# Residual rows kept on chip through the experts, with nine weight slots in place of ten

## The chip, the cores and the metric

The kernel runs on one core of a Trainium2 chip. Its engines are TensorE (PE, matrix products), VectorE (DVE), ScalarE (ACT), GpSimd (POOL) and SyncE (SP, which issues transfers). The metric is the time of one execution on the device, in microseconds; each version is run several times, and the median counts.

## What is computed

One step of a decoder layer on 520 tokens (512 of a prompt, 8 that each continue a sequence of their own), in float32, with 1024 values a token. A mixing part (a state-space scan and a gated MLP over positions) ends in an output projection that is added to the input: the residual rows, x2. Then comes a mixture of 32 experts. Each token takes the best of four groups of eight experts, and the best two experts of it:

```
x = x + mix @ p['w_out']
x = x + _moe(_rmsnorm(x, p['norm2_g']), p)

for e in range(N_EXPERTS):
    a = t @ p['w_gate'][e]
    u = t @ p['w_up'][e]
    out = out + combine[:, e:e + 1] * ((jax.nn.silu(a) * u) @ p['w_down'][e])
```

The result is normalised a last time and written out. An expert's gate and up matrices are 1024 x 512 and its down matrix is 512 x 1024, so an expert has 6 MiB of weights and all have 192 MiB. They are read once.

## The kernel before

**Tokens.** The 520 tokens stand in five tiles of rows, four of 128 and one of 8 (`NT`, `ROWS`). The output projection works through them in the order 0, 4, 1, 2, 3 (`ORDER`). DVE adds each finished tile to the input rows (line 1014), which gives x2; ACT and PE make the normalised rows hn2, which ACT stores in device memory, and the router's logits. DVE then sorts the tokens to the experts.

**Experts.** An expert's first 64 tokens are one tile. POOL gathers their hn2 rows from device memory (line 1278), PE turns them, computes gate and up (`gate_up`), ACT and DVE make the hidden values, PE turns them and applies the down matrix (`down`), and POOL scatters the output rows to `y2_d` (line 1283). The steps of neighbouring tiles overlap: the down product of tile s − 1 follows the gate and up of tile s (`tile_step` of PE, line 1678). Where more than 64 tokens chose an expert, a loop computes further tiles (`further`, line 1646) with the same weights before the ordinary tile; such a loop needs the expert's down matrix at once. The outputs of the last two experts stay on chip.

**Weights.** An array of 128 x 4096 values (2 MiB) is a unit. An expert has three: two for gate and up (its number j is 0 or 1; each has one half of the rows of both matrices) and one for down (j = 2). `UNITS` (line 275) lists the 96 units in the order of use: gate and up of expert e, then down of expert e − 1. The ring has `NSLOT` = 10 slots of one unit each, and unit q lies in slot q mod 10. Slots 6 and 7 hold weights of the mixing part before. SyncE alone issues the loads, and it does so in order (line 373 on): units 0 to 5 once the mixing part has left their place, unit 6 when the output projection is done with its weights, units 7 and 8 when the logits and the stores of hn2 are done. From unit 10 on a load waits until PE has used the unit that held the slot:

```
for q in range(NSLOT, 3 * NE):
    e_old, j_old = UNITS[q - NSLOT]
    if j_old == 0:
        sp.wait_ge(gu_half, e_old + 1)
    elif j_old == 1:
        sp.wait_ge(gu_ps, e_old + 1)
    else:
        sp.wait_ge(dn_ps, e_old + 1)
    load(q)
```

`gu_half` counts first halves of gate and up, `gu_ps` whole ones, `dn_ps` down products.

**Residual rows.** x2 lies in words 36864 to 41983 of a partition of the array `mem`, and slot 9 of the ring covers words 36864 to 40959. So x2 must leave before unit 9 comes. SyncE stores each tile to `x2_d` as soon as DVE has added it (`store_x2`, line 361), and unit 9 waits for these stores and for the first gather (lines 390 to 392). Behind the last weights SyncE reads the rows back (`residual`, line 407): two tiles after tile 29 is done, three among the reads of the expert outputs from `y2_d`. DVE adds the two outputs of each token to its residual row (`add_rows`, line 1174), for which it waits until the three transfers of its tile, 16 counts each, have landed. PE adds the outputs of the last two experts, ACT and DVE normalise, and SyncE writes the result.

Of the kernel before, what the change touches and what calls it, by code (L numbers as in the profile page):

```python
# [7 lines left out]
D = 1024  # L8
DS = 512
NP_, NS = 512, 8  # L10
NTOK = NP_ + NS
NT = 5
ROWS = [128, 128, 128, 128, NS]
# [10 lines left out]
DE = 512  # L24
C = 64
NX = 2 * NTOK // C
NSLOT, UNIT = 10, 4096
FRONT_SLOTS = 6
ARENA = FRONT_SLOTS * UNIT
EPS = 1e-6  # L30
# [10 lines left out]
def build(nc, a, o):  # L41
    f32, i32, bf16 = mybir.dt.float32, mybir.dt.int32, mybir.dt.bfloat16
    ALU, ACT, AX = mybir.AluOpType, mybir.ActivationFunctionType, mybir.AxisListType
    ctx = ExitStack()
    with ctx:
# [3 lines left out]
        def sem(name):  # L49
            return ctx.enter_context(nc.semaphore(name))  # L50


        hn2_d = nc.dram_tensor("hn2_d", (NTOK, D), f32, kind="Internal").ap()
        x2_d = nc.dram_tensor("x2_d", (NTOK, D), f32, kind="Internal").ap()
        y2_d = nc.dram_tensor("y2_d", (2 * NTOK, D), f32, kind="Internal").ap()


# [19 lines left out]
        def view(at, *shape):  # L77
            return at_word(ARENA + at, *shape)
# [59 lines left out]
        x2 = view(12288, NT, D)  # L138
# [24 lines left out]
        def as_bf16(v):  # L163
# [80 lines left out]
        o_ps, o_ev, o_sc = sem("o_ps"), sem("o_ev"), sem("o_sc")  # L244
# [11 lines left out]
        xg_in = [sem(f"xg_in{u}") for u in range(2)]  # L256
# [1 line left out]
        xgT_ps, xgT_ev, gu_ps, sg_rdy, h_done, hT_ps, hT_ev, dn_ps, y0_ev, y1_ev = map(  # L258
            sem, "xgT_ps xgT_ev gu_ps sg_rdy h_done hT_ps hT_ev dn_ps y0_ev y1_ev".split())
        y_in = [sem(f"y_in{t}") for t in range(NT)]  # L260
        x2_out, zero_out, tokens_rdy, cw3_rdy, cw_ps, picks_rdy, rest_out, y_last = map(
            sem, "x2_out zero_out tokens_rdy cw3_rdy cw_ps picks_rdy rest_out y_last".split())
        f_acc, f_ps, f_sum, f_sq, f_rt, f_done, f_out = map(sem, "f_acc f_ps f_sum f_sq f_rt f_done f_out".split())

        block = ctx.enter_context(nc.Block())
# [3 lines left out]
        ORDER = (0, 4, 1, 2, 3)  # L269
        LAST_ORDER = (0, 1, 2, 4, 3)  # L270
# [17 lines left out]
        def as8(s):  # L288
            return ring[:, s, :].rearrange("p (k n) -> p k n", k=KD)
# [8 lines left out]
        def xsrc(t):  # L298
            return (a["x_prompt"][0, t * 128:(t + 1) * 128, :] if t < 4
                    else a["x_sample"].rearrange("b l d -> (b l) d"))  # L300
# [25 lines left out]
        @block.sync  # L326
        def _(sp):
            def unit(s, src):
                sp.dma_start(src[0], src[1]).then_inc(w_full[s], 16)

            for k in range(KD):
                sp.dma_start(xTg[:, k, :], a["x_T"][k]).then_inc(in_k[IN_GROUP[k]], 16)
                sp.dma_start(as8(6)[:, k, :], a["w_vb"][k]).then_inc(in_k[IN_GROUP[k]], 16)
            for t in range(NT):
                sp.dma_start(x2[0:ROWS[t], t, :], xsrc(t)).then_inc(x_in[t // 3], 16)
            unit(7, (ring[:, 7, :], a["w_xa"]))
            sp.wait_ge(vbp_ps, 1)
            unit(6, (ring[:, 6, :], a["w_ga"]))
            sp.wait_ge(xa_ps, 4)
            unit(7, (ring[:, 7, :], a["w_ub"]))  # L340
            sp.wait_ge(ga_ps, 4)
            unit(6, (ring[:, 6, :], a["w_out"][1]))
            sp.wait_ge(vbn, NT)
            sp.dma_start(o[6].rearrange("o b l n -> (o b l) n"), vbs[0:NS]).then_inc(st_out, 16)
            sp.wait_ge(hout_rdy, 1)
            for r in range(2):
                sp.dma_start(o[2 + r], hfin[:, r]).then_inc(st_out, 16)
                sp.dma_start(o[4 + r], hnew[:, r]).then_inc(st_out, 16)
            sp.wait_ge(consts, 5)
            sp.dma_start(y2_d[0:1024, :].rearrange("(a p) n -> p a n", p=128), zeros.unsqueeze(1).to_broadcast([128, 8, D])).then_inc(zero_out, 16)  # L350
            sp.dma_start(y2_d[1024:2 * NTOK, :], zeros[0:2 * NTOK - 1024]).then_inc(zero_out, 16)
            sp.wait_ge(ub_ps, 4)
            unit(7, (ring[:, 7, :], a["w_out"][0]))

            def load(q):

                e, j = UNITS[q]
                s = q % NSLOT
                unit(s, (ring[:, s, :], w_dn[e] if j == 2 else w_gu[2 * e + j]))

            def store_x2(n):

                t = ORDER[n]
                sp.wait_ge(o_ev, n + 1)
                sp.dma_start(x2_d[t * 128:t * 128 + ROWS[t], :], x2[0:ROWS[t], t, :]).then_inc(x2_out, 16)

            sp.wait_ge(s_ev, NH)
            sp.dma_start(g2, a["norm2_g"]).then_inc(rest_in, 16)
            sp.dma_start(brb[:, 0:NG], a["b_router_group"].to_broadcast([128, NG])).then_inc(rest_in, 16)
            sp.dma_start(brb[:, NG:], a["b_router_expert"].to_broadcast([128, NE])).then_inc(rest_in, 16)  # L370
            sp.wait_ge(mixb_rdy, 4)
            sp.dma_start(wr, a["w_router"]).then_inc(rest_in, 16)
            sp.wait_ge(y_ps, 4)
            for q in range(3):
                load(q)
            sp.wait_ge(ya_rdy, 1)
            for q in range(3, 6):
                load(q)
            for n in range(NT - 1):
                store_x2(n)  # L380
            sp.wait_ge(wo_used, 1)
            load(6)
            store_x2(NT - 1)
            sp.wait_ge(o_ps, NT)
            sp.wait_ge(lg_ps, NT)
            load(7)
            sp.wait_ge(hn2_out[0], 48)
            sp.wait_ge(hn2_out[1], 32)
            load(8)
            sp.wait_ge(x2_out, 16 * NT)  # L390
            sp.wait_ge(xg_in[0], 16)
            load(9)

            for q in range(NSLOT, 3 * NE):
                e_old, j_old = UNITS[q - NSLOT]
# [8 lines that stand above are left out]
            sp.dma_start(gfb, a["final_norm_g"].unsqueeze(0).to_broadcast([128, D])).then_inc(rest_in, 16)  # L404
            sp.wait_ge(gu_ps, NE - 2)
            sp.wait_ge(dn_ps, NE - 2)
            def residual(t):
                sp.dma_start(x2[0:ROWS[t], t, :], x2_d[t * 128:t * 128 + ROWS[t], :]).then_inc(y_in[t], 16)

            for t in LAST_ORDER[0:2]:  # L410
                residual(t)
            sp.wait_ge(rest_out, 1)
            for u in range(2):
                sp.wait_ge(y_out[u], 16 * (NE // 2 - 1))
            for n, t in enumerate(LAST_ORDER):
                if n >= 2:
                    residual(t)
                for c in range(2):
                    r0 = c * NTOK + t * 128
                    sp.dma_start(yin[0:ROWS[t], 2 * t + c, :], y2_d[r0:r0 + ROWS[t], :]).then_inc(y_in[t], 16)  # L420
            for n, t in enumerate(LAST_ORDER):
                sp.wait_ge(f_done, n + 1)
                dst = o[0][0, t * 128:(t + 1) * 128, :] if t < 4 else o[1].rearrange("b l d -> (b l) d")
                sp.dma_start(dst, x2[0:ROWS[t], t, :]).then_inc(f_out, 16)
            sp.wait_ge(f_out, 16 * NT)
# [262 lines left out]
        def _(dve):  # L688
# [3 lines left out]
            def link(ins):  # L692

                steps[0] += 1
                ins.then_inc(dve_step, 1)
                dve.wait_ge(dve_step, steps[0])
# [476 lines left out]

            def add_rows(t):
                r = ROWS[t]
                dve.wait_ge(y_in[t], 48)
                for j in range(2):
                    ins = V.scalar_tensor_tensor(x2[0:r, t, :], yin[0:r, 2 * t + j, :], cw[0:r, j, t:t + 1], x2[0:r, t, :],
                                                 ALU.mult, ALU.add)
                    if j == 0:  # L1180
                        link(ins)
                ins.then_inc(f_acc, 1)

            for t in LAST_ORDER:
                add_rows(t)
# [636 lines left out]
```

## Time and profile before

| | |
|---|---|
| median of 3 runs | 763.13 us (761.92 to 764.74) |
| the profiled execution, its own time | 763.51 us |
| its span in the profile | 761.8 us |
| PE busy | 664.8 us (87% of the span) |
| DVE, ACT, POOL busy | 276.1, 160.5, 89.2 us |
| moved by the DMA engines | 246.55 MB |
| mean granted clock of PE | 0.965 of full speed |

Times in the profile count from the start of the span. A line number such as L1363 is that of the instruction in the kernel, or of the helper that issues it: L1363 is every matrix product, L1368 every transposition, L329 every load of a weight unit. Busy times are of instructions; the instruction that issues a transfer is short, and the transfer goes on behind it. For issues there is a second figure, the time from the issue to the landing of the data. In square brackets behind a row stands how long its engine was idle before it, and what ended that.

### The profile page before, as it was taken

How to read it: one execution, taken by the hardware profiler on the slowest of the kernel's cores; microseconds unless marked ns; L12 is line 12 of the kernel's file. 1: busy time of each engine (PE TensorE's matmuls, PEld its weight loads, DVE VectorE, ACT ScalarE, POOL GpSimd, SP SyncE). 2: the span in 40 equal slices, each digit the busy share in tenths (PEclk: the TensorE clock that was granted, in tenths of full speed). 3: DMA queues.
4: the chain of work that ended last, by engine and by line, in shares of the span. 5: the costliest groups of instructions: out<-in, count | busy, mean ns of one | idle time of the engine just before them, and what ended most of it. 6: DMA issues, size and time to landing. Idle time of an engine off the chain costs nothing.

```text
span 761.8 us, 9517 instructions
## 1 busy us (share of the span) xinstructions
PE 664.8 (87%) x3300; PEld 324.0 (43%) x3300; DVE 276.1 (36%) x564; ACT 160.5 (21%) x314; POOL 89.2 (12%) x161
## 2 busy tenths in 40 slices
PE   8999989999997899995899997777778777878895
PEld 4488878854556433331233332222222222323331
DVE  7798995394476311211112111111111111112047
ACT  3687410321513011110011110101000101001023
POOL 4100000000001112121021221111211111121000
PEclk9999999999997999999999999999999989999998
DMA  9422016479247899999999999999999999999992
GB/s 330 194 111 112 1 31 279 147 296 401 88 165 287 319 406 407 404 388 384 431 416 391 405 414 398 418 397 405 409 397 395 412 415 413 405 394 413 422 334 114
DMA packets 29574, 246.55 MB, mean 324 GB/s; under 512 B 6578, under 2 KB 7090, under 8 KB 16592
## 3 DMA queue, kind: packets, MB, share of 16 engines
q1 hardware_dynamic: 22784, 233.95, 76.4%
q0 software_dynamic: 5280, 8.20, 3.3%
q10 hardware_dynamic: 1456, 3.62, 1.3%
q8 instruction: 42, 0.69, 0.4%
q14 instruction: 12, 0.10, 0.0%
HBM read 235.65 MB, written 19.20 MB: 335 GB/s over the span
## 4 chain that ended last, share of the span: by engine, by line
PE 50%; DMA 31%; DVE 11%; ACT 3%; issue 2%; another core or an unknown queue 1%; SPq 0%; ACTq 0%; DVEq 0%
PE psA L1363 27%; DMA mem<-in_w_gu 25%; PE psB L1363 22%; DVE mem L699 5%; DMA mem<-in_w_down 5%; DVE mem L923 1%; DMA mem<-in_w_vb 1%; ACT front_c L632 1%; PE psA L1368 1%; DVE mem L838 1%; ACT mem L640 1%; DVE mem L850 1%; DVE mem L880 0%; ACT mem L682 0%
## 5 line engine op out<-in xcount | busy, mean ns | idle before, releaser
L1363 PE MATMUL psA<-mem 128*64 128x512 f32 (+8 forms) x1380 | 318.4, 525 | 32.7 <-DMA mem<-in_w_down 12.8
L1363 PE MATMUL psB<-mem 128*64 128x512 f32 (+6 forms) x1242 | 277.0, 544 | 42.1 <-DMA mem<-in_w_gu 22.5
L1363 PEld LDWEIGHTS psA<-mem 128*64 128x64 f32 (+4 forms) x1380 | 149.0, 155 | 183.2 <-issue 141.1
L1363 PEld LDWEIGHTS psB<-mem 128*64 128x64 f32 (+2 forms) x1242 | 114.7, 155 | 186.1 <-issue 135.6
L699 DVE TENSOR_TENSOR mem<-mem 128x512 f32<-128x512 f32 (+21 forms) x124 | 68.0, 565 | 24.2 <-ACT mem L546 19.6
L1283 POOL DMA_INDIRECT y_d<-front_c,mem x30 | 27.5, 916 | 288.5 <-DVE front_c L1088 288.5
L1116 DVE TENSOR_TENSOR front_c<-front_c,psB 64x512 f32<-64x512 f32 x15 | 10.4, 690 | 133.3 <-ACT front_c L632 133.3
L1116 DVE TENSOR_TENSOR front_c<-front_c,psA 64x512 f32<-64x512 f32 x15 | 10.3, 690 | 113.1 <-ACT front_c L632 113.1
L1278 POOL DMA_INDIRECT mem<-hn_d,mem x34 | 33.3, 979 | 96.8 <-DVE mem L1048 69.2
L632 ACT ACTIVATE front_c<-psB 64x512 f32<-64x512 f32 x15 | 8.8, 588 | 127.7 <-PE psB L1363 127.7
L632 ACT ACTIVATE front_c<-psA 64x512 f32<-64x512 f32 x15 | 8.8, 588 | 116.3 <-PE psA L1363 116.3
L1088 DVE COPY front_c<-psA 64x512 f32<-64x512 f32 x15 | 10.4, 693 | 59.7 <-PE psA L1363 59.7
L1088 DVE COPY front_c<-psB 64x512 f32<-64x512 f32 x15 | 10.4, 693 | 47.3 <-PE psB L1363 47.3
L643 ACT ACTIVATE front_c<-psA 64x512 f32<-64x512 f32 x15 | 8.9, 591 | 75.1 <-PE psA L1363 75.1
L1368 PE MATMUL psA<-ident,mem 64*128 64x64 f32 (+2 forms) x200 | 18.7, 236 | 5.9 <-DMA mem<-hn_d,mem 4.6
L643 ACT ACTIVATE front_c<-psB 64x512 f32<-64x512 f32 x15 | 8.9, 591 | 64.6 <-PE psB L1363 64.6
L1368 PEld LDWEIGHTS psA<-ident,mem 64*128 64x128 f32 (+2 forms) x200 | 16.1, 139 | 9.8 <-issue 7.1
L1363 PE MATMUL psB<-ident 128*128 128x128 f32 x80 | 14.8, 364 | 3.4 <-POOL mem L1229 2.0
L699 DVE TENSOR_TENSOR mem<-psB,mem 128x512 f32<-128x512 f32 (+2 forms) x23 | 15.0, 707 | 3.1 <-PE psB L1363 3.1
L699 DVE TENSOR_TENSOR mem<-psA,tiny 128x512 f32<-128x512 f32 x18 | 12.4, 692 | 10.0 <-PE psA L1368 8.1
L1363 PEld LDWEIGHTS psB<-ident 128*128 128x128 f32 x80 | 14.0, 273 | 3.6 <-POOL mem L1229 2.0
L1368 PE MATMUL psB<-ident,mem 64*128 64x64 f32 (+1 forms) x152 | 13.6, 229 | 1.5 <-DVE mem L1103 1.5
(235 smaller groups left out, 377.6 us busy)
## 6 DMA issues: line engine op xcount, KB each, us to landing
mem<-in_w_gu SPq DMA_DIRECT2D x64, 2048.0 KB, 38.5
mem<-in_w_down SPq DMA_DIRECT2D x32, 2048.0 KB, 47.3
mem<-in_w_out SPq DMA_DIRECT2D x2, 2048.0 KB, 8.8
y_d<-mem SPq DMA_DIRECT2D x1, 4096.0 KB, 11.8
mem<-y_d SPq DMA_DIRECT2D x8, 512.0 KB, 8.4
mem<-in_x_T SPq DMA_DIRECT2D x8, 260.0 KB, 8.7
mem<-in_w_vb SPq DMA_DIRECT2D x8, 256.0 KB, 9.0
mem<-in_x_prompt SPq DMA_DIRECT2D x4, 512.0 KB, 11.1
```

The lines of the kernel that those rows point to most:

```text
L632: A(sg[64:128, u, :], ps[0:64, 1, :], ACT.Silu).then_inc(sg_rdy, 1)
L640: A(hT[:, u, :, :], ps[:, 2, 0:256].rearrange("p (k c) -> p k c", k=4), ACT.Copy).then_inc(hT_ev, 1)
L643: A(yst[0:C, u, 0:512], ps[0:64, 3, :], ACT.Copy).then_inc(y0_ev, 1)
L699: return V.tensor_tensor(out, x, y, op)
L838: V.tensor_copy(*u_copy(ql, e, 1))
L850: ins = V.scalar_tensor_tensor(v[:, hs], v[:, hs], st[0:r, 44 + 4 * t + h:45 + 4 * t + h], gmg[0:r, hs], ALU.mult, ALU.mult)
L1088: V.tensor_copy(yst[0:C, u, 512:1024], (psA, psB)[u][64:128, 3, :]).then_inc(y1_ev, 1)
L1116: V.tensor_tensor(hh[0:64, u, :], sg[64:128, u, :], ps[64:128, 1, :], ALU.mult).then_inc(h_done, 1)
L1278: return G.indirect_dma_start(out=dst, out_offset=None, in_=hn2_d[:, :], in_offset=bass.IndirectOffsetOnAxis(ap=rows_ap, axis=0), bounds_c ...
L1283: return G.indirect_dma_start(out=y2_d[:, :], out_offset=bass.IndirectOffsetOnAxis(ap=rows_ap, axis=0), in_=src, in_offset=None, bounds_ch ...
L1363: return nc.tensor.matmul(out, lhsT, rhs, start=start, stop=stop, skip_group_check=True)
L1368: return nc.tensor.transpose(out, in_, ident[b0:b0 + p, b0:b0 + p])
```

## The change

The array x2 stays in its place. The ring has nine slots, and the ninth ends where x2 begins. The tensor `x2_d`, its five stores, its five reads and its semaphore go. Unit q lies in slot q mod 9, and units from 9 on wait for PE to be done with unit q − 9; unit 9 thus waits for the first half of tile 0's gate and up, in place of the stores and the first gather. DVE's additions wait for two transfers a tile.

```diff
-NSLOT, UNIT = 10, 4096
+NSLOT, UNIT = 9, 4096
...
-        x2_d = nc.dram_tensor("x2_d", (NTOK, D), f32, kind="Internal").ap()
...
-            def store_x2(n):
-
-                t = ORDER[n]
-                sp.wait_ge(o_ev, n + 1)
-                sp.dma_start(x2_d[t * 128:t * 128 + ROWS[t], :], x2[0:ROWS[t], t, :]).then_inc(x2_out, 16)
-
...
             for q in range(3, 6):
                 load(q)
-            for n in range(NT - 1):
-                store_x2(n)
             sp.wait_ge(wo_used, 1)
             load(6)
-            store_x2(NT - 1)
             sp.wait_ge(o_ps, NT)
             sp.wait_ge(lg_ps, NT)
             load(7)
             sp.wait_ge(hn2_out[0], 48)
             sp.wait_ge(hn2_out[1], 32)
             load(8)
-            sp.wait_ge(x2_out, 16 * NT)
-            sp.wait_ge(xg_in[0], 16)
-            load(9)
...
-            def residual(t):
-                sp.dma_start(x2[0:ROWS[t], t, :], x2_d[t * 128:t * 128 + ROWS[t], :]).then_inc(y_in[t], 16)
-
-            for t in LAST_ORDER[0:2]:
-                residual(t)
             sp.wait_ge(rest_out, 1)
             for u in range(2):
                 sp.wait_ge(y_out[u], 16 * (NE // 2 - 1))
-            for n, t in enumerate(LAST_ORDER):
-                if n >= 2:
-                    residual(t)
+            for t in LAST_ORDER:
                 for c in range(2):
                     r0 = c * NTOK + t * 128
                     sp.dma_start(yin[0:ROWS[t], 2 * t + c, :], y2_d[r0:r0 + ROWS[t], :]).then_inc(y_in[t], 16)
...
-                dve.wait_ge(y_in[t], 48)
+                dve.wait_ge(y_in[t], 32)
```

## Rows read from the trace of the kernel before

**Rows 1.** The page: the chain that ended last, by engine.
```profile
PE 50%; DMA 31%; DVE 11%; ACT 3%; issue 2%; another core or an unknown queue 1%; SPq 0%; ACTq 0%; DVEq 0%
```

**Rows 2.** Windows: width, busy PE, PEld, DVE, ACT, POOL, clock, DMA share, GB/s.
```profile
190.00:219.00 29.00, 28.80 (x134) 16.52 (x132) 15.67 (x62) 14.03 (x21) 0.00 (x0) 1.00 0.22 83
246.00:257.00 11.00, 10.31 (x72) 6.46 (x72) 5.20 (x26) 0.00 (x0) 1.29 (x3) 0.94 0.67 221
260.00:720.00 460.00, 385.95 (x1914) 140.12 (x1916) 67.63 (x100) 49.28 (x95) 70.75 (x123) 0.96 1.01 406
```

**Rows 3.** Waits of PE: waiter <- awaited: us in total, times, longest.
```profile
PE psB L1363 <- DMA mem<-in_w_gu: 22.5, 14, 2.6
```

**Rows 4.** Timeline of PE, tiles 7 and 8: start, us, instruction, count, idle before.
```profile
329.04 10.52 PE L1363 MATMUL psB<-mem 128*64 128x512 f32 x48 [0.20 <-ACT mem L640]
...
340.65 3.65 PE L1363 MATMUL psA<-mem 128*64 128x512 f32 x16 [0.20 <-issue]
...
350.38 8.42 PE L1363 MATMUL psB<-mem 128*64 128x512 f32 x32 [0.78 <-DVE mem L699]
...
364.07 4.97 PE L1363 MATMUL psB<-mem 128*64 128x512 f32 x16 [3.33 <-DMA mem<-in_w_down]
```

**Rows 5.** Timeline of SyncE's issues up to the first tiles; a merged row spans its issues.
```profile
187.65 24.57 SPq L365 DMA_DIRECT2D x_d<-mem  x4
219.05 0.33 SPq L329 DMA_DIRECT2D mem<-in_w_gu  x1
...
236.81 11.55 SPq L329 DMA_DIRECT2D mem<-in_w_gu  x2
255.24 0.33 SPq L329 DMA_DIRECT2D mem<-in_w_down  x1
```

**Rows 6.** Landings (L329), issues at 219.05, 236.81, 255.24, 304.75, 344.35, 664.40, 677.85.
```profile
DMA to landing us min/median/max: 7.7/7.7/7.7
DMA to landing us min/median/max: 10.7/10.7/10.7
DMA to landing us min/median/max: 8.5/8.5/8.5
DMA to landing us min/median/max: 24.2/24.2/24.2
DMA to landing us min/median/max: 39.3/39.3/39.3
DMA to landing us min/median/max: 47.1/47.1/47.1
DMA to landing us min/median/max: 48.4/48.4/48.4
```

**Rows 7.** The page: SyncE's DMA queue: packets, MB, share of 16 engines.
```profile
q1 hardware_dynamic: 22784, 233.95, 76.4%
```

**Rows 8.** Timeline of PE at the end of the experts.
```profile
706.38 3.65 PE L1363 MATMUL psB<-mem 128*64 128x512 f32 x16 [1.62 <-DMA mem<-in_w_gu]
...
736.73 3.65 PE L1363 MATMUL psB<-mem 128*64 128x512 f32 x16 [0.47 <-ACT mem L664]
740.32 1.98 PE L1363 MATMUL psA<-mem,ident 128*128 128x512 f32 x4
```

**Rows 9.** Timeline of DVE and ACT in the tail.
```profile
739.87 7.61 DVE L1178 SCALAR_TENSOR_TENSOR mem<-mem 128x1024 f32<-128x1024 f32 x6 [0.92 <-DMA mem<-y_d]
...
748.63 0.29 ACT L684 ACTIVATE tiny<-tiny 128x1 f32<-128x1 f32 x1
...
749.16 1.28 DVE L1200 SCALAR_TENSOR_TENSOR mem<-psA,tiny,mem 128x1024 f32<-128x1024 f32 x1
```

**Rows 10.** Timeline of SyncE's issues around tile 8 and at the end.
```profile
344.35 29.82 SPq L329 DMA_DIRECT2D mem<-in_w_gu  x2
...
700.00 0.80 SPq L408 DMA_DIRECT2D mem<-x_d  x2
726.02 1.74 SPq L420 DMA_DIRECT2D mem<-y_d  x4
```

More of the change, by code:

```diff
@@ L260, in build @@
         y_in = [sem(f"y_in{t}") for t in range(NT)]
-        x2_out, zero_out, tokens_rdy, cw3_rdy, cw_ps, picks_rdy, rest_out, y_last = map(
-            sem, "x2_out zero_out tokens_rdy cw3_rdy cw_ps picks_rdy rest_out y_last".split())
+        zero_out, tokens_rdy, cw3_rdy, cw_ps, picks_rdy, rest_out, y_last = map(
+            sem, "zero_out tokens_rdy cw3_rdy cw_ps picks_rdy rest_out y_last".split())
         f_acc, f_ps, f_sum, f_sq, f_rt, f_done, f_out = map(sem, "f_acc f_ps f_sum f_sq f_rt f_done f_out".split())
```

## The prediction

> **What bounds the kernel now.** I read the chain of work that ended last first: half of the span on PE and 31% on DMA, so neither alone is the answer [rows 1]. The windows table splits it by stage. While router and output projection run (190 to 219 us) the DMA share is 0.22: the arrays of weights that had room are loaded, and the next must wait. Around the start of the experts (246 to 257) it is 0.67. From 260 to 720 it is 1.01 at 406 GB/s, without a gap, while PE is busy 386 of 460 us [rows 2]. PE's waits confirm it: the largest item in them is gate and up weights, 22.5 us in 14 waits [rows 3]. So the experts are a stream of 96 loads of 2.097 MB. A tile takes PE 11.6 us (its groups at 329.04 and 340.65 [rows 4]) and three loads, over 5 us each as worked out below, so PE uses up its lead and then lives on what lands.
>
> A slot of the ring is a place in that stream. SyncE may issue load q only when the consumer of load q − 10 is done. The load at 255.24 is the first paced by PE: it waits for the first half of tile 0's gate and up [rows 5]. Ahead of it stand loads 0 to 9, the last of them the second of the two that the row at 236.81 merges (it ends at 248.36). A load with the queue to itself lands 7.7 us after issue; the one at 677.85, the last, took 48.4 [rows 6]: some nine units are then queued ahead of PE.
>
> **The change, step by step.**
>
> *Five stores of residual rows go.* SyncE issues them from 187.65 on, each behind a DVE addition [rows 5]. They move 520 rows x 4096 B = 2.13 MB in the stretch with share 0.22 [rows 2]. The weight load among them (219.05) waits for PE to be done with the output projection's weights, not for the stores, and the loads before 237 land long before PE wants them. What is queued behind the stores on SyncE is thus late for other reasons: gain 0.
>
> *The tenth slot goes.* Load 9 no longer starts at 248.03, when the first gather is in, but takes the old place of load 10 at 255.24. Load 8 has landed at 236.81 + 10.7 = 247.5 [rows 5, 6], so the DMA engines idle from then to 255.24, but for two small gathers. In the kernel before, load 9 filled that hole. Afterwards all releases come at the same times, since PE waits for no weight before tile 8: a down array issued at 304.75 lands 24.2 us later, at 328.9 [rows 6], and is used at 340.65 [rows 4]. So each load takes the time of the one that used to follow it: the stream is one unit behind, for good, because there is no later hole to catch up in.
>
> The price is the time of one unit in a full stream. The queue's row gives it: 233.95 MB in 76.4% of 16 engines' span, 582.0 us, is 402 GB/s [rows 7], and 2.097 MB by that is **5.2 us**. Bounds: the window's rate of 406 makes 5.17; the first and last paced loads, 255.24 + 8.5 = 263.7 and 677.85 + 48.4 = 726.3, lie 85 loads apart [rows 5, 6], 5.44 each with the gathers and scatters between them. From below nothing excludes that some of the unit is made up, so 4.3 is kept as the low end: 5.2 less the 0.9 us of the tail, below.
>
> Of the rate, the Trainium skill's "Perfetto Trace Analysis", section Roofline, gives 358 GB/s of HBM for one core of a pair that both stream, and about 435 for a core alone; by these a unit would cost 5.9 or 4.8 us. The trace's 406 lies between, and the sum keeps the trace's value.
>
> *Does the shift reach the end?* At tile 8 (which has a further tile, more tokens than 64 rows hold) PE computes gate and up until 358.8, then waits for that expert's down array, which lands at 364.0 [rows 4]: this landing moves to about 369. PE then works ahead of the stream again for some tiles, but every landing behind moves by the same unit. At the end tile 30 has a further tile too: the second half of its gate and up starts at 706.38, when load 91 lands [rows 8]. That becomes the old landing of load 92, 664.40 + 47.1 = 711.5 [rows 6], **5.1 us** later. From 706.38 on, PE runs without another weight wait to 740.32, where the last products start [rows 8]. The later arrays have room: the last lands at 726.3, one unit later at 731.5, and is wanted at 736.73 + 5.1. So the shift passes to the end in full.
>
> *Could nine slots starve the DMA engines?* The dangerous place is tile 8: SyncE issues a load at 344.35 and the next at 373.84 [rows 10]. The first lands 39.3 us after issue, at 383.7 [rows 6], so some 9 us of work are left when the next comes. After the change the release comes some 5 us later, at 379, for the same 383.7. A load issued at 379 to an empty queue lands at 386.7 (7.7 us); one that follows without a gap lands at 383.7 + 5.2 = 388.9. There remain 2.2 us, so I put 0, and 2 us above it as the high bound, since PE's first 16 products after that wait took 4.97 us in place of 3.65 [rows 4, 8] and could be slower after a longer one. Elsewhere eight to nine units stand in the queue; one less is still a queue.
>
> *Five reads of residual rows go from the tail.* Two are issued at 700.00, behind all weights in SyncE's queue, and three among the reads of expert outputs after 726.02 [rows 10]. They delay no weights. They do delay the expert outputs: DVE waits 0.92 us at 739.87 for such a read [rows 9]. That wait goes, and DVE would finish its ten additions at 746.6 in place of 747.5. But its next critical step, the scaling at 749.16, waits for ACT's square root at 748.63, whose chain hangs on PE's products [rows 9]. So I take 0, with 0.9 as the most. The waits on 32 in place of 48 cost nothing: one read fewer to wait for, on DVE, with nothing new behind it.
>
> **Sum:** 0 + 5.2 + 0 + 0 = +5.2 us. On the profiled execution (763.51 us, span 761.8) that is 768.7; the median of the runs is 0.4 lower, so I forecast **768.3 us**. About 0.5% (3.8 us) is what a measurement of this kernel can tell from no change.
>
> **Rivals.**
>
> *Hidden after all (no change).* If the end were set by PE's own work, so that a late unit only shortens waits elsewhere, the 5.2 us would vanish and at most 0.9 be won: 762.2. PE's 386 busy of 460 us could be read that way, and PE runs unhindered from 706.38 on. Against it: PE starts that run on a landing, and the share of 1.01 from 260 on leaves no room to make up a unit. It would take a product at 706.38 that waits for something other than load 91. Chance 0.12.
>
> *Fewer bytes, less time (faster).* The kernel moves 4.26 MB less, 10.6 us at 402 GB/s: 752.5. This would hold if the removed transfers lay in the full stream. Half lie in the stretch with share 0.22, and the rest behind the last weight, where only 0.92 us of waiting shows. It decides if DVE's additions, not PE, lead the tail. The Trainium skill's "Perfetto Trace Analysis", section Roofline, calls a kernel below the ridge memory-bound; read for the whole kernel, this change would be a gain, and the trace agrees for 260 to 720 alone, where none of these bytes move. Chance 0.06.
>
> *The ring runs dry (slower still).* If the release at tile 8 comes later than the 2.2 us of margin allow, or the ring empties at other tiles, the stream loses up to another unit: 773.5. The backlog of 47 to 48 us late in the stream [rows 6] speaks against it. The Trainium skill's "Perfetto Trace Analysis", section Identifying Performance Opportunities, says that a gap that repeats can mean too few buffers; the trace shows no such gap in the DMA share with ten. Chance 0.08.
>
> **How the numbers follow.** The forecast's own case, one unit late in full, has 0.74; its range is +4.3 to +7.2 on 763.1, so 767.4 to 770.3. Runs of the kernel before lie 1.2 below to 1.6 above their median, so the range is 765.5 to 771.5; it leaves out most of the rivals. Faster: 0.06. Within 0.5%: the hidden case and 0.04 of the forecast's low edge, 0.16. Slower: 0.78.
>
> **What would show it.** Right: no load between 237 and 255, a lower DMA share from 246 to 257, the wait at tile 8 ending at about 369, load 91 landing near 711.5 and the same 55 us behind it; DVE's additions run without a wait, the end unmoved by it. Wrong: landings past 300 at their old times, a DMA share under 0.95 anywhere from 270 to 720, or a tail shorter than 55 us by over 1.

## The result and the profile after

The changed kernel takes 767.49 us (median of 5 runs, 765.65 to 767.90), the kernel before 763.13: a ratio of 1.0049 with a 95% interval of 1.0032 to 1.0066, so +4.4 us where +5.2 was forecast. The profiled execution took 766.89 us; its span is 765.2 us.

The page of the changed kernel, the chain that ended last by engine, beside [rows 1]; DMA has grown from 31% to 40%:

```profile
PE 43%; DMA 40%; DVE 11%; ACT 3%; issue 2%; SPq 0%; ACTq 0%; POOLq 0%; DVEq 0%
```

The page, SyncE's queue (packets, MB, share of 16 engines), beside [rows 7]; it moves 4.26 MB less, as counted:

```profile
q1 hardware_dynamic: 21600, 229.69, 74.4%
```

The windows of the changed kernel, beside [rows 2] (width, busy time of PE, PEld, DVE, ACT, POOL, clock, DMA share, GB/s):

```profile
190.00:219.00 29.00, 28.81 (x134) 16.53 (x132) 15.81 (x63) 13.85 (x21) 0.00 (x0) 1.00 0.12 48
246.00:257.00 11.00, 9.64 (x69) 5.42 (x69) 5.96 (x30) 0.00 (x0) 2.09 (x3) 1.00 0.30 83
251.00:253.00 2.00, 1.91 (x10) 0.77 (x12) 1.69 (x11) 0.00 (x0) 0.07 (x1) 1.00 0.03 8
253.00:255.00 2.00, 2.00 (x12) 0.58 (x9) 1.69 (x10) 0.00 (x0) 1.07 (x2) 1.00 0.00 0
260.00:720.00 460.00, 378.06 (x1904) 137.50 (x1904) 66.12 (x99) 48.76 (x95) 69.76 (x122) 0.96 1.01 407
375.00:380.00 5.00, 5.00 (x24) 1.92 (x26) 0.00 (x0) 0.00 (x0) 1.13 (x2) 1.00 0.99 422
380.00:385.00 5.00, 4.79 (x32) 1.97 (x30) 1.38 (x2) 0.97 (x2) 0.00 (x0) 1.00 1.02 433
```

The stores have left the stretch from 190 to 219 (share 0.22, now 0.12) and nothing was gained by it. From 251 to 255 the DMA engines stand still. The kernel before was loading array 9 there:

```profile
251.00:253.00 2.00, 1.45 (x8) 0.60 (x10) 1.69 (x12) 0.00 (x0) 0.00 (x0) 1.00 1.03 442
253.00:255.00 2.00, 2.00 (x12) 0.60 (x10) 1.69 (x10) 0.00 (x0) 0.77 (x2) 1.00 0.78 328
```

From 260 on the stream is as full as it was, at the same rate.

SyncE's issues in the changed kernel, beside [rows 5, 10] (start, duration; a merged row spans its issues):

```profile
236.14 18.97 SPq L328 DMA_DIRECT2D mem<-in_w_gu  x2
258.22 0.33 SPq L328 DMA_DIRECT2D mem<-in_w_down  x1
...
342.36 0.33 SPq L328 DMA_DIRECT2D mem<-in_w_down  x1
378.69 3.76 SPq L328 DMA_DIRECT2D mem<-in_w_gu  x2
...
729.46 5.11 SPq L400 DMA_DIRECT2D mem<-y_d  x10
```

The first row holds load 8 at 236.14 and load 9 at 254.78: a hole of over 18 us between two issues. The third and fourth are the dangerous place, tile 8. Their landings, in that order:

```profile
DMA to landing us min/median/max: 41.1/41.1/41.1
DMA to landing us min/median/max: 9.7/9.7/9.7
```

The first of them lands at 383.5, the second at 388.4, 4.9 us apart and with a DMA share of 0.99 and 1.02 there: no gap, as worked out.

PE in the changed kernel, beside [rows 4, 8] (start, duration, count, idle before and what ended it):

```profile
251.09 7.09 PE L1343 MATMUL psA<-mem 128*64 128x512 f32 x32 [0.69 <-DVE mem L679]
...
368.77 5.10 PE L1343 MATMUL psB<-mem 128*64 128x512 f32 x16 [7.94 <-DMA mem<-in_w_down]
...
709.73 3.65 PE L1343 MATMUL psB<-mem 128*64 128x512 f32 x16 [1.64 <-DMA mem<-in_w_gu]
...
743.69 1.98 PE L1343 MATMUL psA<-mem,ident 128*128 128x512 f32 x4
```

The wait at tile 8 ends at 368.77 in place of 364.07, and load 91 lands at 709.7 in place of 706.4. Behind it the span has 765.2 − 709.7 = 55.5 us, as before (761.8 − 706.4 = 55.4): the tail gave nothing back. DVE shows why, beside [rows 9]:

```profile
737.20 12.64 DVE L1158 SCALAR_TENSOR_TENSOR mem<-mem 128x1024 f32<-128x1024 f32 x10
749.76 0.16 DVE L1179 RECIPROCAL tiny<-tiny 128x1 f32<-128x1 f32 x1
...
752.34 0.16 DVE L1179 RECIPROCAL tiny<-tiny 128x1 f32<-128x1 f32 x1 [1.10 <-ACT tiny L664]
```

Its ten additions now run without the wait of 0.92 us, and it then stands idle for 1.10 us for ACT. The wait has only moved.

### The profile page after: what moved, and what is told of

Read it like the earlier page. It is cut to its first block, busy times and chain, and to the rows that moved or that the text cites. A ratio compares the mean times of both kernels' runs of the same rounds, so it can differ in the third digit from the quotient of the medians.

```text
span 765.2 us, 9506 instructions
## 1 busy us (share of the span) xinstructions
PE 658.5 (86%) x3300; PEld 321.7 (42%) x3300; DVE 276.0 (36%) x564; ACT 160.6 (21%) x314; POOL 89.2 (12%) x161
## 4 chain that ended last, share of the span: by engine, by line
PE 43%; DMA 40%; DVE 11%; ACT 3%; issue 2%; SPq 0%; ACTq 0%; POOLq 0%; DVEq 0%
DMA mem<-in_w_down 33%; PE psA L1343 26%; PE psB L1343 17%; DMA mem<-in_w_gu 6%; DVE mem L679 5%; DVE mem L903 1%; DMA mem<-in_w_vb 1%; ACT front_c L612 1%; DVE mem L818 1%; DMA mem<-hn_d,mem 1%; ACT mem L620 1%; DVE mem L830 1%; DVE mem L860 0%; ACT mem L662 0%; DVE mem L896 0%
## 5 line engine op out<-in xcount | busy, mean ns | idle before, releaser
L1343 PE MATMUL psB<-mem 128*64 128x512 f32 (+6 forms) x1242 | 273.7, 538 | 45.2 <-DMA mem<-in_w_gu 19.5
L1343 PE MATMUL psB<-ident 128*128 128x128 f32 x80 | 13.2, 336 | 3.4 <-POOL mem L1209 2.0
L1343 PEld LDWEIGHTS psB<-ident 128*128 128x128 f32 x80 | 12.3, 244 | 3.5 <-POOL mem L1209 2.0
```

Source lines behind the costliest of these rows:

```text
L1343: return nc.tensor.matmul(out, lhsT, rhs, start=start, stop=stop, skip_group_check=True)
```

## The experiments

The theory: the experts are one full stream of loads; the change leaves the DMA engines without work ahead of it, so the stream is one unit late, and the removed copies lie beside the path. The rivals: fewer slots starve the stream; the copies' removal gives something back; PE sets the end. The times below are medians of their own comparisons, in which the kernel before had 763.0 to 763.6 us.

**The changed kernel once more.** No edit.

> The changed kernel once more, for its spread and as the partner of the other runs. Theory (the stream of weights is one unit late, and a unit in a stream without gathers and scatters takes 4.9 us: 2.097 MB at the 427 to 433 GB/s of the windows in PE's long wait at tile 8): +4.4 to +4.9 us on the kernel before, 767.5 to 768.0. Rival (a unit costs 5.2 us, and the removed stores and reads give 0.8 back): the same 767.5. In the profile, load 91 lands 3.4 to 5 us later than in the kernel before and the stretch behind it stays at 55.5 us.

Measured: 767.88 us, ratio 1.0052 (1.0035 to 1.0070). Both theories forecast this time, so the run doesn't tell them apart. Nor can one profile: two profiles of the same program differ by more than the theories do. Its products of tile 0 start at 253.41 and the product that waits for load 91 at 712.37, against 251.09 and 709.73 above.

**The slot alone.** The kernel before with nine slots and all its copies.

```diff
-NSLOT, UNIT = 10, 4096
+NSLOT, UNIT = 9, 4096
...
             sp.wait_ge(x2_out, 16 * NT)
-            sp.wait_ge(xg_in[0], 16)
-            load(9)
```

> The kernel before with nine slots, its five stores and five reads of residual rows kept: the slot alone. Theory (the copies cost nothing, the unit costs all): 767.5, as the changed kernel, to within 0.5 us. Rival (the copies' removal gives 0.8 us back from a unit of 5.2): 768.3. Rival of fewer bytes (the copies cost 2 us or more on the path): over 769.5.

Measured: 767.17 us, 1.0057 (1.0044 to 1.0071), the same as the changed kernel. The slot makes the whole difference; the five stores and the five reads, 2.13 MB each way, cost nothing that the times can show. The interval, 766.6 to 768.7, rules out the rival of fewer bytes, but not the 768.3 of the other. The profile bounds that one: DVE waits for the reads even longer than in the kernel before, and the stretch behind load 91 (708.15) is 764.0 − 708.2 = 55.8 us, only 0.3 more than in the changed kernel:

```profile
742.22 7.61 DVE L1176 SCALAR_TENSOR_TENSOR mem<-mem 128x1024 f32<-128x1024 f32 x6 [1.50 <-DMA mem<-y_d]
```

**Ten slots, with the hole.** The kernel before; load 9 also waits for the first half of tile 0's gate and up.

```diff
             sp.wait_ge(xg_in[0], 16)
+            sp.wait_ge(gu_half, 1)
             load(9)
```

> The kernel before, ten slots and all copies, but load 9 also waits for the first half of tile 0's gate and up, so that it and load 10 are issued together at about 255 us. Theory (what costs is the hole ahead of 255 us, not the number of slots): 767.5 to 768.0, though the queue is as deep as before. Rival (nine slots starve the stream, depth is what costs): 763.1, as the kernel before.

Measured: 767.68 us, 1.0053 (1.0039 to 1.0067). The queue has its ten slots and the copies are all there, and the time is that of the changed kernel. So it isn't the number of slots that costs but the hole. Its windows (columns as above):

```profile
246.00:257.00 11.00, 10.31 (x72) 8.04 (x74) 6.90 (x32) 1.64 (x3) 2.43 (x4) 0.85 0.25 96
...
253.00:255.00 2.00, 1.31 (x13) 0.62 (x12) 1.76 (x10) 0.00 (x0) 0.00 (x0) 1.00 0.04 8
255.00:257.00 2.00, 2.00 (x12) 0.61 (x10) 1.69 (x10) 0.00 (x0) 0.33 (x2) 1.00 0.00 0
```

The same standstill as in the changed kernel, made by a wait alone.

**The price of a unit.** The changed kernel with eight arrays left out but for 16 columns.

```diff
-                unit(s, (ring[:, s, :], w_dn[e] if j == 2 else w_gu[2 * e + j]))
+                n = 16 if j == 2 and e in SLIVERS else UNIT
+                unit(s, (ring[:, s, 0:n], w_dn[e][:, 0:n] if j == 2 else w_gu[2 * e + j]))
```

> The changed kernel with eight of the 96 arrays (down arrays of tiles 15, 17, 18, 20, 22, 23, 25 and 27) not read but for 16 columns of each: eight units less in the full stream; the output uses what lay in the slots. It measures the price of a unit. Theory (4.9 us each): 39 us less than the changed kernel, 728.5. Rival (5.2 us each): 41.8 less, 725.7. Rival (PE's own work sets the end of the experts): under 15 us less.

Measured: 730.02 us, 0.9567 (0.9555 to 0.9579). Against the changed kernel's 767.88 that is 37.9 us for eight units, 4.7 each; the two intervals, 765.9 to 768.6 and 729.3 to 731.1, are 34.8 to 39.3 apart, 4.4 to 4.9 each. A sliver isn't free, though: in the trace the eight slivers land 0.2 to 0.4 us behind the load ahead of them, 2.5 us in all. With these a whole unit comes to between 4.4 and 5.2 us. The run points below 5.2 and doesn't exclude it.

In the changed kernel PE's own work doesn't set the end: nearly all of the time of the missing loads came out. It isn't far from doing so. In this run's profile PE waits for weights last at 658.34, and the 48 products whose last 16 need load 91 run without a wait:

```profile
658.34 3.65 PE L1345 MATMUL psA<-mem 128*64 128x512 f32 x16 [0.66 <-DMA mem<-in_w_down]
...
665.85 11.83 PE L1345 MATMUL psB<-mem 128*64 128x512 f32 x48
```

**Eight slots.** The changed kernel with one slot less (the buffer of the expert outputs had to move).

```diff
-NSLOT, UNIT = 9, 4096
+NSLOT, UNIT = 8, 4096
...
-            load(8)
```

> The changed kernel with eight slots in place of nine (the outputs' buffer moves to slots 0, 1 and the old place of slot 8). Theory: one more unit late, 4.7 us by the eight removed units of the sliver run (37.9 us), and now the queue does run dry at tile 8: the load issued at 342 lands at 383.5 as before, but the next is issued at about 383.5, so the DMA engines idle for about 3 us there: +7.7 us on the changed kernel, 775.5, with a DMA share below 0.8 from 380 to 385. Rival (a slot costs one unit and no more, no starving): 772.5. Rival (the ring starves at every tile): over 785.

Measured: 773.89 us, 1.0138 (1.0114 to 1.0161): 6.0 us on the changed kernel's 767.88 (5.6 if each is taken from its own kernel before), between the unit alone (4.7) and the unit with a gap of 3 us (7.7). The gap is there. SyncE's issues and the windows at tile 8:

```profile
338.45 6.20 SPq L328 DMA_DIRECT2D mem<-in_w_gu  x2
382.43 0.33 SPq L328 DMA_DIRECT2D mem<-in_w_down  x1
```

```profile
375.00:380.00 5.00, 3.88 (x18) 1.25 (x16) 0.69 (x1) 0.59 (x1) 0.74 (x1) 0.94 0.97 410
380.00:385.00 5.00, 5.00 (x26) 1.88 (x24) 0.00 (x0) 0.00 (x0) 0.39 (x2) 1.00 0.49 147
385.00:390.00 5.00, 4.80 (x32) 1.91 (x30) 1.38 (x2) 0.97 (x2) 0.00 (x0) 1.00 0.99 423
```

A share of 0.49 over 5 us is 2.5 us without work, where nine slots had none (1.02). Starving thus begins between nine and eight slots, and it begins at the tile with a further tile. How much of the 2.5 us reaches the end the times don't tell: with an interval of some 2 us either way, the 6.0 takes in 4.7 as well as 7.7. The profile suggests that some of it does:

```profile
250.63 7.09 PE L1342 MATMUL psA<-mem 128*64 128x512 f32 x32 [0.69 <-DVE mem L678]
...
716.07 3.65 PE L1342 MATMUL psB<-mem 128*64 128x512 f32 x16 [1.43 <-DMA mem<-in_w_gu]
```

From the start of tile 0's products to the product that waits for load 91 it is 465.4 us, against 458.6 and 459.0 in the two profiles of the changed kernel: 6.4 to 6.8 more, where one unit makes 4.7.

**An earlier start, in quarters.** If the start of the stream counts, loading into parts of a slot as PE leaves them should gain. The first four paced loads come in quarters, in the changed kernel and in the kernel before.

```diff
+                if q < NSLOT + 4:
+                    load_quarters(q, e_old, j_old)
+                    continue
...
+                    if half and e < 2 and k % 4 < 3:
+                        ins.then_inc(gu_q, 1)
```

> The changed kernel in which the first four paced loads come in quarters, each issued as soon as PE has done the matching quarter of tile 0's or 1's gate and up: the stream starts some 2.7 us earlier, with nine slots and the same bytes. Theory (each us by which the stream starts earlier is a us of time): 2.4 us less than the changed kernel, 765.4. Rival (the slots' number is what costs): no change, 767.7. Rival (smaller transfers cost more than they bring): over 768.

> The kernel before with the same quarters. Here load 9 keeps the DMA engines at work until about 254.4 and the hole that quarters can close is 254.4 to 256.5: 2.1 us less than the kernel before, 761.1. Rival (the end does not follow the start of the stream): 763.2.

Measured: 769.74 us, 1.0069 (1.0042 to 1.0095), for nine slots and 765.82, 1.0024 (1.0010 to 1.0038), for ten: both medians lie some 2 us above what they were made from. For ten slots the interval bears that out; for nine it overlaps the changed kernel's (1.0035 to 1.0070). The nine-slot one shows a price that I had set at nothing (the windows, then the products of tile 0):

```profile
251.00:253.00 2.00, 2.00 (x6) 0.48 (x4) 1.66 (x11) 0.00 (x0) 0.18 (x1) 0.50 0.03 8
257.00:259.00 2.00, 2.00 (x10) 0.43 (x6) 0.00 (x0) 0.00 (x0) 0.00 (x0) 1.00 1.00 231
267.00:269.00 2.00, 2.00 (x14) 0.62 (x11) 0.00 (x0) 0.16 (x1) 0.00 (x0) 1.00 1.05 386
269.00:271.00 2.00, 1.80 (x17) 1.04 (x17) 1.38 (x2) 0.81 (x2) 0.00 (x0) 1.00 1.05 387
271.00:273.00 2.00, 2.00 (x12) 0.63 (x10) 0.00 (x0) 0.00 (x0) 0.00 (x0) 1.00 1.05 386
...
250.32 8.78 PE L1361 MATMUL psA<-mem 128*64 128x512 f32 x32 [0.69 <-DVE mem L697]
```

From 267 on the engines are busy throughout (1.05), but in runs of 2 KB they move 386 GB/s, against 422 to 433 at whole loads above. The first quarters moved less still, 231 GB/s at a share of 1.00; why is not shown. This profile has a second delay, which is not shown to come from the quarters: after 40 products from 242.37 on and the first of tile 0, the granted clock was 0.50 (1.2 GHz) from 251 to 253, and tile 0's products took 8.78 us in place of 7.09. The profile is of one of the slower of its six runs, which fall in two groups, 767.1 to 768.6 and 770.9 to 772.1. The quarters' price is thus better read from the ten-slot version, where tile 0's products took 7.09.

**An earlier start, in halves of 8 KB runs.** The rows of a unit are laid in the order of use, so that a half is one run in each partition.

```diff
-given["w_gu"] = np.stack(halves, 2).transpose(0, 1, 4, 2, 3, 5).reshape(2 * NE, 128, UNIT)
+given["w_gu"] = np.stack(halves, 2).transpose(0, 1, 4, 3, 2, 5).reshape(2 * NE, 128, UNIT)
...
+                    if half and e < 2 and k % 4 == 1:
+                        ins.then_inc(gu_q, 1)
```

> The changed kernel in which the first four paced loads come in two halves, each a run of 8 KB in every partition (the host lays the gate and up rows of a unit in the order in which PE uses them). The quarters moved runs of 2 KB and the windows from 267 to 277 us showed 380 to 391 GB/s for them, against 410 to 434 for whole loads. Theory (the start of the stream counts in full, and the quarters lost more in rate than they won): the first half is issued 1.7 us earlier than a whole load, 766.1. Rival (an earlier start brings nothing): 767.9. Rival (any division costs): over 769.

> The kernel before with the same halves. Load 9 keeps the DMA engines at work until about 255, so halves can close 1.5 us of the hole that is left: 761.9 against 763.5 for the kernel before. Rival (an earlier start brings nothing): 763.5.

Measured: 766.64 us, 1.0040 (1.0026 to 1.0054), for nine slots, 1.2 less than the 767.88 but with intervals that overlap; 763.22, 1.0007 (0.9996 to 1.0018), for ten: no change. The rate of the later halves is whole again, but the first ones ran at about 300 GB/s:

```profile
257.00:259.00 2.00, 2.00 (x16) 0.82 (x12) 0.00 (x0) 0.41 (x1) 0.00 (x0) 1.00 0.93 299
...
267.00:269.00 2.00, 2.00 (x12) 0.70 (x10) 0.00 (x0) 0.00 (x0) 0.00 (x0) 1.00 1.02 426
```

So an earlier start is not shown to pay; that what it won went into slower first transfers is argued from these windows. Of the theory that the stream's start counts, the runs show one side: a start that is one unit later costs a unit. No version that reads all weights beats the kernel before.

**The kernel before once more.** No edit.

> The kernel before once more, for a second profile of it: the start of tile 0's gate and up and the landing of load 91 move by up to 3 us from one execution of the changed kernel to the next, and this tells how much of the difference between the first two profiles is such scatter. Theory (a unit costs 4.7 us): from the start of tile 0's products to the product that waits for load 91 it takes some 454 us, 4 to 5 less than the 456.5 to 459.0 of the changed kernel's kin. Time: 763.3.

Measured: 763.19 us, 1.0002 (0.9992 to 1.0012). Its two ends of the stream:

```profile
252.82 7.09 PE L1363 MATMUL psA<-mem 128*64 128x512 f32 x32 [0.69 <-DVE mem L699]
...
706.00 3.65 PE L1363 MATMUL psB<-mem 128*64 128x512 f32 x16 [1.48 <-DMA mem<-in_w_gu]
```

That is 453.2 us from one to the other (454.8 in the first profile), against 458.6 and 459.0 in the two of the changed kernel, 456.5 with nine slots and copies, 458.2 with ten slots and the hole: four longer streams, none within a microsecond of the shorter two.

## Why the prediction was right, point by point

*The stores cost nothing.* Right: the slot alone gives the whole change, and the DMA share where the stores were is low with them (0.22) and without (0.12).

*The lost slot leaves a hole, and the stream is one unit late.* Right, and shown apart from the number of slots: ten slots with the hole take as long as nine.

*A unit costs 5.2 us.* This is the term that was mis-sized, by less than 1 us: a stream that is one unit late, measured four times, cost 4.4, 4.6, 3.9 and 4.4 us, and eight units less make 4.7 each (4.4 to 5.2 with what the slivers still took). I had divided all bytes of SyncE's queue by all of its busy time [rows 7]. That rate is an average over stretches in which gathers and scatters share the engines; those remain when a unit is taken away or added, so the unit's price goes by the rate without them. The windows from 375 to 385 of the changed kernel, in which POOL issues one scatter (375.5) and then nothing, show 422 and 433 GB/s, which make 5.0 and 4.8. That this is the cause of the difference is argued, not shown. That the price is under 5.2 is likely, since all four medians and the eight units point that way, but three of the five intervals still take in 5.2.

*The shift reaches the end in full.* Right in kind. From the first profile of each kernel, load 91 is only 3.4 us late; the means over two profiles of each kernel, 711.05 and 706.19, are 4.9 apart. Behind it 55.4 to 55.5 us stayed in all four.

*Nine slots don't starve at tile 8.* Right, with the margin as small as it was worked out: by the 7.7 us that a load with the queue to itself took, the load issued at 378.69 would have landed at 386.4; it landed in the full stream at 388.4, which leaves 2.0 us (2.2 forecast). One slot less and the share falls to 0.49.

*The reads in the tail give 0, at most 0.9.* Right: DVE's wait went and one of 1.10 us for ACT came; with nine slots and the reads the stretch behind load 91 is only 0.3 us longer.

*The rivals.* The interval of the ratio begins at 1.0032, so the hidden and the faster case (ratios of 0.999 and 0.986) are out; that the loss is over 0.5% it doesn't settle. The queue that runs dry, the rival for slower still, comes with the next slot given up. The rule of the Trainium skill that stood for the faster one ("Perfetto Trace Analysis", section Roofline: below the ridge a kernel is memory-bound) holds for the stream alone: eight units less there took 37.9 us off, while the change moved 4.26 MB less elsewhere and the time went up.

*The range.* Its ends don't follow from the working given: 767.4 less 1.2 and 770.3 and 1.6 more make 766.2 and 771.9, not 765.5 and 771.5. The measured 767.49 lies in both.

## What to carry to other kernels

Where a stretch of the kernel is a full stream of transfers, cost an edit by what it does to the stream's start and to its contents, not by the bytes that it saves elsewhere. A buffer given up cost the time of one buffer's transfer here, because it opened a hole ahead of the stream, and the DMA engines ran dry only when a second one went; look for that at the longest stretch in which nothing is released. To price a transfer, look also at the rate in a window in which it is alone: here that makes 4.8 to 5.0 us, the queue's average 5.2, and a stream one unit late cost 3.9 to 4.6.

## What the runs showed that was not expected

Runs of 2 KB in a partition were moved at 386 GB/s by engines that were busy all the time, against 422 to 433 for whole loads with 16 KB in a partition. The kernel with ten slots took 2.2 us longer with them than its own kernel before (763.64), though its first paced load was issued 1.1 us after the start of tile 0's products (253.50), in place of 3.7 us (251.55). The Trainium skill's "DMA: Bandwidth & Descriptors", section Specifications, names 512 B as the least for the full rate of the line; here four times as much did not reach it.

The start of tile 0's products moved from 251.1 to 253.4 us between two profiles of the changed kernel, most of it with the 40 products that keep PE busy ahead of it. They took 4.73 us in the first profile of the changed kernel and 6.88 in the second:

```profile
243.78 4.73 PE L1343 MATMUL psB<-ident 128*128 128x128 f32 x40 [1.43 <-DVE mem L1028]
```

```profile
244.69 6.88 PE L1343 MATMUL psB<-ident 128*128 128x128 f32 x40 [1.43 <-DVE mem L1028]
```

The granted clock tells the two apart, 1.00 (2.4 GHz) in the first and 0.50 (1.2 GHz) in the second:

```profile
244.00:248.00 4.00, 4.00 (x37) 4.00 (x37) 3.25 (x12) 1.63 (x3) 2.10 (x2) 1.00 0.91 370
```

```profile
244.00:248.00 4.00, 3.31 (x15) 3.32 (x16) 3.58 (x19) 1.71 (x3) 2.10 (x2) 0.50 0.97 408
```

In the first profile PE did 37 products in these 4 us, in the second 15. The same wait of 1.43 us stands ahead of both groups; why the clock differed is not shown. An effect of 4 us in one profile each could not have been read from those two starts.
